# A macaron decoder layer on eight cores: residual passes in halves, probabilities turned last, output weights later, and one engine for the last tile

### What is the reference?

```python
def layer(x):
    x = layer_norm(ALPHA * x + 0.5 * swiglu_ffn(x, w1_gate, w1_up, w1_down), g1, b1)
    u = x @ w_in + b_in                           # 2048 -> 1024 q, 128 k, 128 v, 2 x 1024 conv
    q, k, v, conv_in = split(u)
    attn_out = sliding_window_attention_with_sinks(q, k, v, sinks)   # 16 heads of 64, 2 kv heads, window 128
    conv_out = conformer_conv_group(conv_in, dw_w, dw_b, g, b)       # a*sigmoid(gate), causal depthwise 31, norm, silu
    mixed = concatenate([attn_out, conv_out]) @ w_out + b_out
    x = layer_norm(ALPHA * x + mixed, g2, b2)
    x = layer_norm(ALPHA * x + 0.5 * swiglu_ffn(x, w2_gate, w2_up, w2_down), g3, b3)
    return x                                      # (4, 2048, 2048) float32; d_ff = 5632
```

### What does the change do?

The output weights 2 and 3 are loaded behind the last piece, and 4 and 5 behind the square of (6, 1). Weights 0 and 1 go one pair later. The residual passes of tiles 1 to 4 become sixteen half passes of 1024 columns: three in q pieces, thirteen behind the gates of the first thirteen pairs. In a step of attention, TensorE turns the probabilities after the values and the turned output, not before them, and ScalarE copies in the same order. The last normalisation of the first half of the convolution follows the last sum of the second. The rows `r` and the down weights of the first three blocks load one unit later. At the end VectorE makes all of tile 8, in columns 0 to 1151 and 1152 to 2047, and the second pass of each earlier tile follows the fourth quarter of the next.

```diff
--- before.py
+++ after.py
@@ -24,7 +24,7 @@
 BLOCKS = [12, 11, 11, 10]
 BLOCK0 = [0, 12, 23, 34]
 HC = 1060
-YS = 1536
+YS = 1152
 
 
 C_LN1G, C_LN1B, C_LN2G, C_LN2B = 0, 16, 32, 48
@@ -206,8 +206,6 @@
         ao_ok = sig("ao_ok")
         aT_ok = sig("aT_ok")
         outp = sig("outp")
-        yn_a = sig("yn_a")
-        yn_p = sig("yn_p")
         yn_v = sig("yn_v")
 
 
@@ -508,12 +506,12 @@
             def attn_iter(it):
                 if 0 <= it + 3 < NB:
                     scores(it + 3)
-                if 0 <= it + 1 < NB:
-                    turn_p(it + 1)
                 if 0 <= it < NB:
                     values(it)
                 if 0 <= it - 1 < NB:
                     turn_o(it - 1)
+                if 0 <= it + 1 < NB:
+                    turn_p(it + 1)
 
             def taps(c, h, b):
                 PE.wait_ge(dg_ok, c)
@@ -665,9 +663,6 @@
                         if F.f == 1 and n > 0 and q == 2:
                             affine(1, tiles[n - 1], xb, tiles[n - 1] * 128, C_LN1G, C_LN1B)
                     tile_root(2 * F.f - 1, t)
-                if F.f == 2:
-                    ACT.wait_ge(small, (3, 8, "nmr"))
-                    yn_a.by(e.activation(r[:, 8, YS:D], r[:, 8, YS:D], AF.Identity, bias=st[:, 8, 13:14], scale=st[:, 8, 12:13]), 8)
 
             n0 = 0
             for fb in range(4):
@@ -700,18 +695,18 @@
                 ex.by(e.activation(sv[:, 16:20], sv[:, 12:16], AF.Exp), ("sink", t))
 
             def attn_iter(it):
+                if 0 <= it - 1 < NB:
+                    t = it - 1
+                    b, i = task(t)
+                    ACT.wait_ge(mm, ("aT", t))
+                    aT_ok.by(e.activation(M[:, 2 * b:2 * b + 2, (i - 1) * 128:i * 128],
+                                          bankb[3][:, 0:256].rearrange("p (c t) -> p c t", c=2), AF.Copy), t)
                 if 0 <= it + 1 < NB:
                     t = it + 1
                     ACT.wait_ge(mm, ("pT", t))
                     if t >= 2:
                         ACT.wait_ge(mm, ("o", t - 2))
                     pT_ok.by(e.activation(pT_t[t % 2][:].rearrange("p a b -> p (a b)"), bankb[6], AF.Copy), t)
-                if 0 <= it - 1 < NB:
-                    t = it - 1
-                    b, i = task(t)
-                    ACT.wait_ge(mm, ("aT", t))
-                    aT_ok.by(e.activation(M[:, 2 * b:2 * b + 2, (i - 1) * 128:i * 128],
-                                          bankb[3][:, 0:256].rearrange("p (c t) -> p c t", c=2), AF.Copy), t)
                 if 0 <= it + 2 < NB:
                     softmax(it + 2)
 
@@ -872,6 +867,19 @@
 
                 DVE.wait_ge(*row)
                 res_v.by(e.scalar_tensor_tensor(r[:, t, :], r[:, t, :], st[:, t, 14:15], G[:], ALU.add, ALU.mult), (f, t, 0))
+
+            def residual_step(n):
+
+                t, h = 1 + n % 8 // 2, n % 2
+                part = r[:, t, h * 1024:(h + 1) * 1024]
+                if n < 8:
+                    res_v.by(e.scalar_tensor_tensor(part, part, st[:, t, 14:15], rowG[:, h * 1024:(h + 1) * 1024], ALU.add, ALU.mult), (1, t, 0, h))
+                else:
+                    DVE.wait_ge(res_v, (1, t, 0, h))
+                    DVE.wait_ge(res_v, "row")
+                    res_v.by(e.scalar_tensor_tensor(part, part, st[:, t, 12:13], rowB[:, h * 1024:(h + 1) * 1024], ALU.mult, ALU.add), (1, t, 1, h))
+                if h == 1:
+                    res_v.seen[(1, t, n // 8)] = res_v.n
 
             def res_root(f, t, B, row):
 
@@ -1030,6 +1038,8 @@
                         diagonals(0)
                     if piece == ("q", 6, 0):
                         diagonals(1)
+                    if piece[1:] in ((3, 0), (5, 0), (7, 0)):
+                        residual_step((piece[1] - 3) // 2)
                 elif piece[0] == "taps":
                     add_conv(piece[1], piece[2])
                     if piece[2] == 1 and piece[1] + 2 < 8:
@@ -1040,18 +1050,17 @@
                         stats_var(0)
                     gate(c, g, u)
 
-                    if u < 4:
-                        res_mean(1, 1 + u, rowG, (row_in[0], ("g", 1)))
-                    elif u < 8:
-                        res_root(1, u - 3, rowB, (res_v, "row"))
+                    if u < 13:
+                        residual_step(3 + u)
                     u += 1
             stats_mean(0)
             for c in range(4):
                 conv_norm(0, c)
             add_conv(6, 1)
-            for c in range(4, 8):
+            for c in range(4, 7):
                 conv_norm(0, c)
             add_conv(7, 1)
+            conv_norm(0, 7)
             stats_var(1)
             stats_mean(1)
 
@@ -1105,16 +1114,16 @@
                     for q in range(4):
                         for t in FFN2.tiles:
                             add_down(FFN2, fb, q, t)
-            def last_mean(t, n):
+            def last_mean(t, a, b):
 
                 DVE.wait_ge(row_in[0], ("g", 3))
-                yn_v.by(e.scalar_tensor_tensor(r[:, t, 0:n], r[:, t, 0:n], st[:, t, 14:15], rowG2[:, 0:n], ALU.add, ALU.mult), (t, 0))
-
-            def last_root(t, n):
+                yn_v.by(e.scalar_tensor_tensor(r[:, t, a:b], r[:, t, a:b], st[:, t, 14:15], rowG2[:, a:b], ALU.add, ALU.mult), (t, a, 0))
+
+            def last_root(t, a, b):
 
                 DVE.wait_ge(row_in[2], ("b", 3))
-                DVE.wait_ge(yn_v, (t, 0))
-                yn_v.by(e.scalar_tensor_tensor(r[:, t, 0:n], r[:, t, 0:n], st[:, t, 12:13], rowB2[:, 0:n], ALU.mult, ALU.add), (t, 1))
+                DVE.wait_ge(yn_v, (t, a, 0))
+                yn_v.by(e.scalar_tensor_tensor(r[:, t, a:b], r[:, t, a:b], st[:, t, 12:13], rowB2[:, a:b], ALU.mult, ALU.add), (t, a, 1))
 
             for t in FFN2.last_tiles:
                 for q in range(4):
@@ -1123,12 +1132,13 @@
                         tile_sums(3, t - 1, (down, (2, 3, 3, t - 1)))
                     if t > 1 and q == 1:
                         tile_rstd(3, t - 1)
-                        last_mean(t - 1, D)
-                    if t > 1 and q == 2:
-                        last_root(t - 1, D)
+                        last_mean(t - 1, 0, D)
+                if t > 1:
+                    last_root(t - 1, 0, D)
             tile_stats(3, 8, (down, (2, 3, 3, 8)))
-            last_mean(8, YS)
-            last_root(8, YS)
+            for a, b in ((0, YS), (YS, D)):
+                last_mean(8, a, b)
+                last_root(8, a, b)
 
 
         def pool_program():
@@ -1174,7 +1184,7 @@
                         if j >= loaded:
                             load(("gate", F.f, j)); load(("up", F.f, j))
                         c = j - BLOCK0[fb]
-                        if c in (3, 5, 7):
+                        if c in ((3, 5, 7) if fb == 3 else (4, 6, 8)):
                             load_down(F, fb, (c - 3) // 2)
                         if c == 9 and fb == 3:
                             load_down(F, fb, 3)
@@ -1229,19 +1239,15 @@
                     if g == 0 and 1 <= c <= 6:
                         POOL.wait_ge(h4_in[(c - 1) % 2], (c - 1, 1))
                         load(("cg", c + 1)); load(("ca", c + 1))
-                    if (c, g) == (3, 1):
+                    if (c, g) == (4, 1):
                         POOL.wait_ge(res_v, (1, 4, 1))
                         load_out(0); load_out(1)
-                    if (c, g) == (7, 0):
-                        POOL.wait_ge(ex, ("p", NB - 1))
-                        POOL.wait_ge(h4_in[0], (6, 0))
-                        load_out(2); load_out(3)
+            POOL.wait_ge(ex, ("p", NB - 1))
+            load_out(2); load_out(3)
             POOL.wait_ge(mm, ("o", NB - 1))
-            POOL.wait_ge(h4_in[0], (6, 1))
-            load_out(4)
             conv_square(6, 1)
             POOL.wait_ge(h4_in[1], (7, 1))
-            load_out(5)
+            load_out(4); load_out(5)
             conv_square(7, 1)
             load(("out", 6)); load(("out", 7))
             POOL.wait_ge(mm, ("ca", 7, 2))
@@ -1250,12 +1256,6 @@
             for j in range(2):
                 load(("gate", 2, j)); load(("up", 2, j))
             ffn(FFN2, 2)
-            POOL.wait_ge(yn_a, 8)
-            POOL.wait_ge(row_in[0], ("g", 3))
-            yn_p.by(e.tensor_tensor(r[:, 8, YS:D], r[:, 8, YS:D], rowG2[:, YS:D], ALU.mult), 0)
-            POOL.wait_ge(row_in[2], ("b", 3))
-            POOL.wait_ge(yn_p, 0)
-            yn_p.by(e.tensor_tensor(r[:, 8, YS:D], r[:, 8, YS:D], rowB2[:, YS:D], ALU.add), 1)
 
 
         def sp_program():
@@ -1264,7 +1264,7 @@
             const_in.by(e.dma_start(out=rep[:], in_=rep_d[:, :]), "idf")
             const_in.by(e.dma_start(out=cst[:], in_=cst_d[:, :]), "cst")
             for i in range(9):
-                SP.wait_ge(mm, ("up", 1, 3 + i, 0))
+                SP.wait_ge(mm, ("up", 1, 4 + i, 0) if i < 8 else ("up", 1, 11, 1))
                 r_in[i].by(e.dma_start(out=r[:, i, :], in_=xr_d[i * 128:(i + 1) * 128, :]), "x")
```

(6 more changed lines are left out.)

### What does the profiler show before the change?

The page is one execution under the profiler, slowest core; times in us unless marked ns, Lnnn a source line. Parts: engine busy times, 40 slices in busy tenths (PEclk is TensorE's granted clock), DMA queues, the critical chain, the costliest instruction groups (busy, mean ns, idle before and its releaser), DMA issues.

```text
span 2412.3 us, 33418 instructions; the slowest of 8 cores (2405.4 to 2412.3 us)
## 1 busy us (share of the span) xinstructions
PE 2345.7 (97%) x13256; PEld 1204.4 (50%) x13256; DVE 710.5 (29%) x1358; ACT 419.2 (17%) x1033; POOL 179.1 (7%) x307
## 2 busy tenths in 40 slices
PE   7999999999999999999989899999999999999997
PEld 3565456545664566545555345444444444444443
DVE  0111211121112211577775446342201220121128
ACT  0000000000000000455555426000000000000012
POOL 1000000000000000000022200000000001000000
PEclk9999999999999999999999999999999999999999
DMA  8984147412752177125355571864075318523723
GB/s 136 178 163 94 21 77 118 65 30 41 114 88 46 18 114 109 24 64 131 61 111 121 106 155 42 134 109 100 4 129 97 59 20 132 96 42 57 129 59 123
DMA packets 50553, 212.15 MB, mean 88 GB/s; under 512 B 5728, under 2 KB 8800, under 8 KB 42336
## 3 DMA queue, kind: packets, MB, share of 16 engines
q0 software_dynamic: 37872, 165.30, 41.6%
q1 hardware_dynamic: 12528, 44.70, 5.8%
HBM read 360.51 MB, written 14.75 MB: 156 GB/s over the span
## 4 chain that ended last, share of the span: by engine, by line
PE 87%; DVE 4%; ACT 3%; DMA 3%; issue 2%; POOL 0%; DVEq 0%; SPq 0%; ACTq 0%; POOLq 0%
PE ps L342 52%; PE ps L358 23%; PE ps L567 4%; PE ps L533 2%; PE ps L438 2%; DMA wring<-w1g 1%; ACT e L698 1%; ACT xb L656 1%; ACT junk L647 1%; PE ps L524 1%; DMA wring<-w1u 1%; DVE stt L944 1%; PE ps L403 1%; DMA scr<-hch 0%; DVE r L826 0%
## 5 line engine op out<-in xcount | busy, mean ns | idle before, releaser
L342 PE MATMUL ps<-xg,wring 128*128 128x384 bf16 x4016 | 656.6, 327 | 3.7 <-DMA wring<-w1g 2.2
L342 PE MATMUL ps<-M,wring 128*128 128x512 bf16 x2816 | 608.6, 379 | 0.0
L342 PEld LDWEIGHTS ps<-xg,wring 128*128 128x128 bf16 x4016 | 393.7, 98 | 266.5 <-issue 8.0
L358 PE MATMUL ps<-dring,hT 128*128 128x512 bf16 x2312 | 500.0, 379 | 0.0
L809 DVE TENSOR_TENSOR hT<-sil,ps 128x384 bf16<-128x384 f32 (+1 forms) x220 | 133.7, 608 | 1132.8 <-PE ps L342 1118.7
L342 PEld LDWEIGHTS ps<-M,wring 128*128 128x128 bf16 x2816 | 275.4, 98 | 331.8
L638 ACT ACTIVATE sil<-ps 128x384 f32<-128x384 f32 (+1 forms) x220 | 117.4, 533 | 1665.3 <-PE ps L342 1644.6
L358 PEld LDWEIGHTS ps<-dring,hT 128*128 128x128 bf16 x2312 | 226.2, 98 | 272.5
L826 DVE SCALAR_TENSOR_TENSOR r<-ps,r 128x512 f32<-128x512 f32 x272 | 186.0, 690 | 372.8 <-PE ps L358 372.8
L358 PE MATMUL ps<-dlast,hT 128*128 128x512 bf16 x680 | 148.4, 379 | 0.0
L533 PE MATMUL ps<-xb,wring 128*128 128x352 bf16 x768 | 121.7, 317 | 1.1 <-DMA wring<-win 1.1
(11 more groups left out here) (127 smaller groups left out, 1080.7 us busy)
## 6 DMA issues: line engine op xcount, KB each, us to landing
wring<-w2g POOLq DMA_DIRECT2D x44, 512.0 KB, 6.6
wring<-w2u POOLq DMA_DIRECT2D x44, 512.0 KB, 6.8
wring<-w1g POOLq DMA_DIRECT2D x43, 512.0 KB, 5.5
wring<-w1u POOLq DMA_DIRECT2D x43, 512.0 KB, 7.1
wring<-win POOLq DMA_DIRECT2D x26, 512.0 KB, 6.1
dring<-w1d POOLq DMA_DIRECT2D x8, 1408.0 KB, 16.5
dring<-w2d POOLq DMA_DIRECT2D x8, 1408.0 KB, 16.1
r<-xr SPq DMA_DIRECT2D x9, 1024.0 KB, 8.3
```

The lines of the kernel that those rows point to most:

```text
L342: i = e.matmul(bank[b][:, 0:n], w[:, k, :], ffn_input(F, g, k), start=(k == 0), stop=(k == KC - 1))
L358: i = e.matmul(bank[b][:, :], hT[F.f][:, c, col:col + 128], w[:, c, :], start=(c == 0), stop=(c == nb - 1))
```

### How fast was the old version?

| what | us |
|---|---|
| device time, median of the runs | 2414.3 |
| profiled execution, its own time | 2413.39 |
| span of the slowest core in the profile | 2412.3 |
| TensorE matmuls busy | 2345.7 (97%) |
| VectorE busy | 710.5 (29%) |
| ScalarE busy | 419.2 (17%) |
| GpSimd busy | 179.1 (7%) |

### What was predicted before the run?

TensorE was taken to set the end, with gains only where it idles. Terms 7 - 3.5 + 2 + 5 + 1.5 + 2 gave 14 us less, taken as 13 for overlap: 2401 us, range 2391 to 2411.

### Faster or slower?

The edit hardly moved the run time (-0.47%).

The kernel after takes 2400.05 us (median) where the kernel before took 2413.6 us in the same comparison: the ratio is 0.9953, 95% interval 0.9939 to 0.9967, so 11.3 us less by the ratio and 13.6 us by the medians. The prediction said 2401 us, in a range of 2391 to 2411.

The account below looks back on a forecast made before the run.

Parts of the forecast that it names:

- The halves: Mixer's first eight projection pairs: half passes cut the 8.04 us loop to some 6.9; 7 us won, 3.5 given back elsewhere.
- The turn of the probabilities last: Mixer's attention steps: values and other turn ahead of the wait for exponentials remove much of 0.58 us; 2 us in all.
- The output weights: End of the mixer: loading weights 2 and 3 later saves 4 us of TensorE's wait and 1 us of clock.
- The prediction's way to the other side: All eight moved halves (9.4 us) lie on the path and output weights reach the output projection late, ending at 2418 us.
- The last sum before the last normalisation: End of the mixer: the last normalisation placed behind the last sum shortens a 4.30 us wait by 1.5 us.
- The tail: Kernel's end: VectorE alone needs about 4.7 us, and tile 7's root pass leaves the sums' way; 2 us less.
- The feed-forward stretches are full: Both feed-forward parts: TensorE has no idle time there, so later rows and down weights should move nothing.

### Why was the prediction right in the sum, and which of its steps were not?

The time fell from 2413.6 to 2400.05 us, the ratio being 0.9953 (0.9939 to 0.9967). The main cause is that TensorE waits less in the mixer, for two reasons: the output weights 2 and 3 no longer load beside the convolution's store and shifted loads (putting them back in front of the pair (7, 1) alone made the mean span of the cores 4.6 us longer and cost 4.0 us between the last scores and the output projection), and the residual passes stand in halves in the loop that bounds the first pairs (whole passes alone cost 5.3 us in the q pieces and the pairs, and 3.3 us in the mean span). The tail gave 2.6 us, and the start 2.0 us that the prediction had not counted.

**The halves: right in kind, and near in size.** The prediction had the whole pass of 2.34 us in a loop over VectorE, ScalarE and GpSimd of 8.04 us, and forecast 6.9 us with halves: 7 us won, less 3.5 us for the halves moved to other pieces. The loop measured 6.98 us. With whole passes alone in the kernel after it is 8.04 us again, and the first-pair-to-last-scores stretch goes from 137.42 to 143.88 us (6.5 us won by the halves), against 1.1 us paid in the q pieces (97.76 against 96.62 us). So moving the halves cost less there than the 3.5 us forecast, and 5.3 us were won over the two stretches and not 3.5; about 1.5 us of them were lost again at the end of the mixer, and 3.3 us are left in the mean span. That this is so near to 3.5 is in part luck.

**The turn of the probabilities last: the step failed.** Turning the probabilities behind the values and the turned output was to hide most of the 0.58 us wait for the exponentials, 2 us in all. The wait was hidden, and the one behind it took its place: the values, now in front, wait 0.55 us for VectorE to empty their bank, because the op that empties it ends at the same time as the last exponential, at 1174.69 us and 1174.70 us in one such step. With the turn in front again, 7.3 us of waiting for the exponentials came back and the 6.2 us for the bank went; a TensorE-bound step took 8.47 us that way and 8.45 us with the turn last, and the mean span was 2394.3 and 2394.6 us. The prediction took one wait away and did not ask which was the next to end.

**The output weights: right in kind and size, with a part given back.** Forecast for loading the output weights 2 and 3 later: 4 us of waiting and 1 us of clock. From the last scores to the last pair the kernel took 4.7 us less. The wait for the shifted tiles of (7, 0) fell from 4.25 to 1.39 us in the mean of the cores, 2.9 us; the rest is not taken apart core by core, but the rows show what a long wait can do behind itself: with the weights early, taps took 3.38 to 3.61 us after waits of 5.4 to 6.2 us (granted clock 0.51 on one core before), and after, 1.91 us behind waits of 1.2 to 1.6 us, at a clock of 1.00. Unforeseen was that the later weights now load beside the last shifted tiles: the taps of (7, 1) wait 2.37 us, where they waited 0.13. The prediction's way to the other side also came true in a small part: on two of the six cores counted TensorE waited for a late output weight behind that, 1.14 and 0.19 us.

The store and the shifted loads go over SyncE's queue, the weights over GpSimd's, and yet the store is held up: with two weights of 512 KB issued a few us before it, 3.75 to 7.06 us pass from its issue to that of the shifted loads, over the eight cores, and without them 1.98 to 2.04 us. With the weights later it is the next store that is held up, that of (7, 1), for 4.6 to 6.4 us instead of 2.1 to 2.5. The Trainium skill, page "DMA: Bandwidth & Descriptors", section "Queues, rings and completion order", says that each DMA engine takes turns between the queues it has work for, a packet at a time; by that rule, two queues slow each other. The trace agrees, as both stores are slow only where the weights load beside them, but no run shows the turns themselves.

**The last sum before the last normalisation: the step failed in this kernel.** Forecast 1.5 us, as one normalisation off a 4.30 us wait. In the kernel after, the old order costs nothing that stands out of the spread (21.59 against 21.07 us from the last pair to the 32 matmuls, 64.0 against 64.3 from the last scores). The step was sized on a wait that another part of the same change removed: once the weights load later, the shifted tiles of (7, 1) come last there. Where those tiles are in time, the forecast was near: with the weights back in front and the new order, the wait before the last sums was 2.9 us on all eight cores, and with the old order, before, 3.8 to 4.3 us. So the saving was there and another wait took its place, as with the turn.

**The tail: right in size, wrong in its parts.** Forecast 2 us, measured 2.6 us (15.66 to 13.10 us; 15.69 us when put back). The prediction gave it mainly to GpSimd's slow passes. By the timelines, on core 3 before the per-row scale of tile 8 was ready 6.9 us after the last matmul (2396.7 to 2403.6), and on core 0 after 5.0 us (2378.2 to 2383.3): 1.9 us come from moving VectorE's 2.35 us pass over tile 7 behind the last quarter, where it overlaps ScalarE's squares. From the scale to the last store 5.9 us became 5.5 us, so VectorE alone is worth only 0.4 us; its four passes took 5.3 us (2383.38 to 2388.64), not the 4.7 forecast. This split is read from the two timelines; the two parts were put back together, not one by one. The contention was real: beside GpSimd, VectorE took 2.62 us for 1536 columns (1.71 ns a column), alone 1.42 us for 1152 (1.23 ns). The Trainium skill, page "GPSIMD Engine Reference", section "Key points", says that GpSimd shares its interfaces to SBUF, the cores' working memory, with VectorE and that they collide when VectorE's instruction has two SBUF inputs; this pass has two, and the trace agrees. What it cost the end isn't shown: GpSimd ended last, and its two passes, both partly beside VectorE's, took 1.93 and 2.59 us.

**"The feed-forward stretches are full": the step failed, by 2.0 us.** It was read from 480 busy us of 480, late in the first part; the stretch of 30 to 500 us had 467.7 of 470, with a single wait of 2.2 us for a weight at 88 us. There a down weight of 1536 KB stood in front of the ring's two weights of 512 KB on their queue, and a row tile of 1024 KB came on another: on core 3 the gate weight took 24.8 us to land, 20.8 with the down weight alone in front, 9.2 with the row tile alone early and 9.1 after. Seven of the eight cores waited before, and no core in those three kernels. Rows early alone (209.64 us to the first down projection) and down weights early alone (209.60) both keep the gain of the kernel after (209.43, against 211.41 before), so one of the two loads out of the way is enough and the other half of the change is free. Later down weights brought no other visible gain.

Right in the sum, then, with 2 us too many for the turn and 1.5 us too many for the last sum set off by 2 us at the start and 0.6 us in the tail. That the sum came within 1 us of the measured time is luck in that part. The 1.1 us more from the 32 matmuls to the last matmul (1021.84 against 1020.71 us) come mostly from two cores: the late output weight (1.14 and 0.19 us) and a granted clock of 0.98 from 2300 to 2380 us on both, against 1.00 on the two others read. Left open are 0.6 us of the 2.0 at the start, as the waits at 88 us come to 1.4 us in the mean, and how the clock's share divides over the mixer.

### What carries over to other kernels?

When a change takes away the wait that ends last, find the one that ends just before it: here it ended 0.01 us earlier, and the reordering brought nothing that could be measured. Parts of one change that shorten waits of the same stretch don't add; size each on the rows as the others leave them. Read the busy time of every window, not of a sample: of 2.3 us missing in 470 most were a real gain, and a load moved by one unit took it. When a load is moved away from one transfer that someone waits for, look at which transfer it now stands beside.

### What did the runs show that was not expected?

Two large loads on different queues were needed together to starve TensorE at the start (first down projection at 211.41 us with both early, 209.60 to 209.64 with either). A transfer of some 2 us on one queue took 3.3 to 7.1 us beside two loads of 512 KB on another. After a wait of 2.96 us, the 32 taps took 3.50 us at a granted clock of 0.52, so that a wait can cost half as much again behind itself (1.59 us here). It is no rule of the wait's length alone: after 1.17 us they took 1.91 us and after 2.05 us (core 1 of the kernel after) 3.50, but after 3.89 us on core 4 of the kernel before again 1.91, at a clock of 1.00.
